# An encoder block on eight cores: no barrier ahead of the up units, the first exponential moved to the front of a slot, the scaling of x1 on GpSimd, and earlier tiles for part two

### What does this kernel compute?

```python
def encoder_layer(x, c, ...):                       # run on x_prompt (8 x 2048) and x_sample (2 x 8192), width 1024
    sh1, sc1, g1, sh2, sc2, g2 = split(silu(c) @ w_ada + b_ada, 6)
    h = rmsnorm(x, norm1_g) * (1 + sc1) + sh1
    q, k, v, u = split(h @ w_in, [512, 1024, 1536])
    a = neighborhood_attention(rmsnorm(q), rmsnorm(k), v, rpb)   # 8 heads of 64, 8 x 16 window on a 64-wide grid
    p = multiscale_pool(u, w_pool, pool_scale)
    x = x + g1 * (concat(a, p) @ w_out)             # "x1" in the kernel
    h = rmsnorm(x, norm2_g) * (1 + sc2) + sh2       # "xn2", then "h2T" in the kernel
    up = dwconv3(h @ w_up, conv_w, conv_b)
    gate, val = split(up, 2)
    y = (silu(gate) * val) @ w_down
    return x + g2 * y
```

### Which lines change?

The barrier goes; TensorE runs up unit 0 between the last two transposes of the output tiles, and units 0, 1 and 2 wait for what they need of the PSUM banks and h2T. Only the last pair of output tiles uses banks 4 and 7 for its transposes, and VectorE modulates a pair one tile earlier. Part two's halo tile becomes output tile 12 of 17. In the slots with an output tile, ScalarE does the head's first exponential ahead of the denominators, the sum of squares after the second exponential, and GpSimd scales x1. The load of weight block 4 is issued when GpSimd reaches unit 3. Part two's x tiles 3 and 4 have buffers of their own and are loaded with the first three; its five early tiles are taken up at down steps 5, 10, 15, 20 and 25 behind the up units where they were at 2, 8, 14, 20 and 26, and the ones of the value tile are written during the down steps.

```diff
 def out_order(part):
-    return list(range(16)) + [16] * part
+    return list(range(12)) + [16] * part + list(range(12, 16))
...
-    return [[2 * m, 2 * m + 1] for m in range(8)] + [[16]] * part
+    if part == 0:
+        return [[2 * m, 2 * m + 1] for m in range(8)]
+    return [[2 * m, 2 * m + 1] for m in range(6)] + [[12], [13, 14], [15, 16]]
...
-def tr_banks(pr):
-    return (4, 7) if pr in (5, 7) else (0, 1)
+def tr_banks(part, pr):
+    return (4, 7) if pr == NPAIR[part] - 1 else (0, 1)
...
+        xe = [af32(10 + 4 * i, [1024]) for i in range(2)]
...
-        PRO = [DN_LAG + FUNITS - 32 + 6 * t for t in range(5)]
+        PRO = [FUNITS + 5 + 5 * t for t in range(5)]
+        def x_tile(part, t):
+            if part == 1 and t in (3, 4):
+                return xe[t - 3], l_xe[t - 3], 16
+            before_t = sum(1 for k in range(t) if k % 3 == t % 3 and not (part == 1 and k in (3, 4)))
+            return xt[t % 3], l_xt[t % 3], 16 * (x_use[part][t % 3] + before_t + 1)
-        def stage_barrier(eng, k):
-            eng.drain().then_inc(stage, 1)
-            eng.wait_ge(stage, 4 * k)
...
```

TensorE:

```diff
-                    pe.wait_ge(a_xn2, o0 + m + 1)
+                    if m < 8:
+                        pe.wait_ge(g_xn2, 8 * part + m + 1)
+                    else:
+                        pe.wait_ge(a_xn2, 8 * part + m - 7)
...
-                stage_barrier(pe, 1 + part)
+                transposes2(NS[part] - 2)
...
                         if i % 4 == 0:
                             pe.wait_ge(l_wup[n % 5], 16 * (wup_use[part][n % 5] + n // 5 + 1))
+                        if i == 0:
+                            pe.wait_ge(d_evac2, r0_ + NPAIR[part] - 1)
+                        if i == 1:
+                            pe.wait_ge(d_x1, o0 + NS[part])
+                        if i == 2:
+                            pe.wait_ge(d_evac2, r0_ + NPAIR[part])
...
+                        if i == 0:
+                            transposes2(NS[part] - 1)
```

ScalarE and VectorE:

```diff
-                    if tail >= 1:
-                        x1_sum(tail - 1)
+                    if 0 <= tail < 8:
+                        probs(4 * sl.head)
                     if last.head is not None:
                         den_ln(last.head)
                     if last.qk is not None:
                         head_rstd(last.qk)
-                    if tail >= 1:
-                        x1_ln(tail - 1)
                     if last.head is not None:
                         den_exp(last.head)
-                    if tail >= 1:
-                        x1_rstd(tail - 1)
-                    if sl.head is not None:
+                    if sl.head is not None and tail < 0:
                         probs(4 * sl.head)
...
                         probs(4 * sl.head + 1)
                     if tail >= 1:
-                        x1_scale(tail - 1)
+                        x1_sum(tail - 1)
+                        x1_ln(tail - 1)
+                        x1_rstd(tail - 1)
...
-                for n in range(8, NS[part] + 3):
-                    if n < NS[part]:
-                        add_x1(n)
+                for n in range(8, NS[part]):
+                    add_x1(n)
...
-                    m = n - 3
...
-                stage_barrier(dve, 1 + part)
+                    m = n - 2
+                    pr = pair_of(part, m)
+                    if m >= 7 and OPAIRS[part][pr] == [12]:
+                        halo_columns()
+                    elif m >= 7 and m == OPAIRS[part][pr][-1]:
+                        modulate2(pr, range(8))
+                modulate2(NPAIR[part] - 1, range(8))
```

GpSimd and the transfer queue:

```diff
+                def keep_xn2(n):
+                    k = 8 + n % 8
+                    pool.wait_ge(a_rstd2, o0 + n + 1)
+                    pool.tensor_scalar(out=xn2[n % 4], in0=x1[n % 8], scalar1=stat[:, k * 2 + 1:k * 2 + 2],
+                                       scalar2=None, op0=ALU.mult).then_inc(g_xn2, 1)
...
-                else:
-                    pool.wait_ge(p_up, FUNITS)
-                    pool.memset(vaug[:, :, :, 64:128], 1.0).then_inc(g_ones, 1)
-                    pool.wait_ge(d_dn, 32)
...
+                    if si >= base[-1] + 1:
+                        keep_xn2(si - base[-1] - 1)
...
+                keep_xn2(7)
                 pool.wait_ge(p_PV, s0 + NUNIT)
...
-                pool.wait_ge(stage, 4 * (1 + part))
-                load_up(part, 4)
...
+                    if k == 3:
+                        pool.wait_ge(st_x1[0], 16 * stx(part, NS[part] - 1, 0))
+                        load_up(part, 4)
...
+                    if part == 0 and k == FUNITS + 8:
+                        pool.memset(vaug[:, :, :, 64:128], 1.0).then_inc(g_ones, 1)
...
+                for t in pre:
+                    if t + 3 > 4 * part:
+                        sp.wait_ge(g_xn, n0 + (t if part == 0 or t > 2 else 2) + 1)
                         load_xt(part, t + 3)
...
                     if part == 0 and k == 150:
-                        for t in range(3):
+                        for t in range(5):
                             load_xt(1, t)
-                    if part == 0 and k + 1 in PRO[0:2]:
-                        t = PRO.index(k + 1) + 3
-                        sp.wait_ge(g_xn, NT[0] + t - 2)
-                        load_xt(1, t)
```

More of the change, by code:

```diff
@@ L359, in out_bank, with tr_before @@
     return 2 if n < 8 or n % 2 == 0 else 5
-def tr_banks(pr):
-    return (4, 7) if pr in (5, 7) else (0, 1)
-def tr_before(pr):
-    return max((p for p in range(pr) if tr_banks(p) == tr_banks(pr)), default=None)
+def tr_banks(part, pr):
+    return (4, 7) if pr == NPAIR[part] - 1 else (0, 1)
+def tr_before(part, pr):
+    return max((p for p in range(pr) if tr_banks(part, p) == tr_banks(part, pr)), default=None)
 NPAIR = [8, 9]
@@ L558, in build_nc @@
         G = abf(141, [GSLOTS, 256])
-        cg = [af32(165 + i, [256]) for i in range(3)]
+        cg = [af32(166.75 + i, [256]) for i in range(3)]
         cv = [af32(174 + i, [256]) for i in range(3)]
@@ L575, in hbuf, with pT2 @@
             return w[:, :, 0:64 * n].rearrange("p k (h r x) -> p k h r x", h=4, x=16)
-        def pT2(pr, kc):
-            b = tr_banks(pr)[kc // 4]
+        def pT2(part, pr, kc):
+            b = tr_banks(part, pr)[kc // 4]
             return bank(b).bitcast(BF16).rearrange("p (k t) -> p k t", k=4)[:, kc % 4, :]
@@ L592, in build_nc @@
         d_setup = sem("d_setup")
-        stage = sem("stage_done")
         l_win = [sem("l_win0"), sem("l_win1")]
         l_wpool = sem("l_wpool")
+        l_xe = [sem("l_xe%d" % i) for i in range(2)]
         l_mpool = sem("l_mpool")
@@ L641, in build_nc @@
         d_x1 = sem("d_x1")
+        g_xn2 = sem("g_xn2")
         d_hcat = sem("d_hcat")
@@ L682, in build_nc, with stx @@
         wup_use = [[0] * 5, [9, 9, 9, 9, 8]]
-        PRO = [DN_LAG + FUNITS - 32 + 6 * t for t in range(5)]
-        x_use = [[0] * 3, [6, 5, 5]]
+        def stx(part, n, slot=None):
+            slot = n % 8 if slot is None else slot
+            return sum(1 for p in range(part + 1) for m, s in enumerate(out_order(p))
+                       if s < 16 and m % 8 == slot and (p < part or m <= n))
+        PRO = [FUNITS + 5 + 5 * t for t in range(5)]
+        x_use = [[0] * 3, [6, 5, 5]]
+        def x_tile(part, t):
[3 more added lines that the diff above has]
+            return xt[t % 3], l_xt[t % 3], 16 * (x_use[part][t % 3] + before_t + 1)
         tab_use = [[0] * 3, [11, 11, 10]]
-        def stage_barrier(eng, k):
-            eng.drain().then_inc(stage, 1)
-            eng.wait_ge(stage, 4 * k)
         def pe_program():
@@ L905, in transposes2 @@
                             pe.wait_ge(d_qk, q0 + len(QK[part]))
-                        elif tr_before(pr) is not None:
-                            pe.wait_ge(d_evac2, r0_ + tr_before(pr) + 1)
+                        elif tr_before(part, pr) is not None:
+                            pe.wait_ge(d_evac2, r0_ + tr_before(part, pr) + 1)
                         else:
@@ L913, in transposes2 @@
                                 pe.wait_ge(d_hcat, 1)
-                    pe.wait_ge(a_xn2, o0 + m + 1)
+                    if m < 8:
+                        pe.wait_ge(g_xn2, 8 * part + m + 1)
+                    else:
+                        pe.wait_ge(a_xn2, 8 * part + m - 7)
                     M = 128 if order[m] < 16 else 2
                     for kc in range(8):
-                        ins = pe.transpose(pT2(pr, kc)[:, pos * 128:pos * 128 + M],
+                        ins = pe.transpose(pT2(part, pr, kc)[:, pos * 128:pos * 128 + M],
                                            xn2[m % 4][0:M, kc * 128:(kc + 1) * 128], ident[0:M, 0:M])
@@ L992, in pe_program @@
                 outputs(4 * last.head + 3)
-                for n in range(8, NS[part] + 2):
-                    if n < NS[part]:
-                        out_half(n, 0)
-                        out_half(n, 1)
+                for n in range(8, NS[part]):
```

(44 more changed lines are left out.)

### What does the profiler show before the change?

The page is one execution under the profiler, slowest core; times in us unless marked ns, Lnnn a source line. Parts: engine busy times, 40 slices in busy tenths (PEclk is TensorE's granted clock), DMA queues, the critical chain, the costliest instruction groups (busy, mean ns, idle before and its releaser), DMA issues.

```text
span 1808.7 us, 38257 instructions; the slowest of 8 cores (1797.4 to 1808.7 us)
## 1 busy us (share of the span) xinstructions
PE 1615.0 (89%) x11678; PEld 1011.7 (56%) x11678; DVE 1149.9 (64%) x2482; ACT 969.2 (54%) x2058; POOL 592.0 (33%) x616
## 2 busy tenths in 40 slices
PE   0599979878989999999876999997889999999997
PEld 0354435435767777777533544443467777777773
DVE  0346756656867777777533587766478777777771
ACT  1256756665644444444415578767656444444440
POOL 5232104001534434443443311220044343443432
PEclk9999999999999999999998999999989999999999
DMA  9996697867979943346443133566655343434311
GB/s 179 195 184 144 138 252 256 276 214 183 161 158 176 258 151 128 130 167 219 124 160 131 55 121 112 174 229 204 234 183 163 133 141 118 142 139 142 128 60 70
DMA packets 107003, 295.29 MB, mean 163 GB/s; under 512 B 9106, under 2 KB 35890, under 8 KB 106548
## 3 DMA queue, kind: packets, MB, share of 16 engines
q0 software_dynamic: 58080, 129.25, 31.3%
q1 hardware_dynamic: 48724, 163.59, 27.3%
HBM read 279.43 MB, written 55.07 MB: 185 GB/s over the span
## 4 chain that ended last, share of the span: by engine, by line
PE 69%; DMA 9%; DVE 9%; issue 7%; ACT 4%; POOL 1%; another core or an unknown queue 1%; DVEq 0%; ACTq 0%; SPq 0%; POOLq 0%
PE ps L1019 29%; PE ps L1035 15%; PE ps L760 6%; PE ps L742 5%; PE ps L894 4%; DMA s_arena<-w_ada 3%; DMA s_arena<-rpbT 3%; DVE s_arena L1509 2%; PE ps L791 2%; DMA s_arena<-w_up 2%; DVE s_arena L1489 2%; PE ps L829 1%; DVE s_arena L1382 1%; DVE s_arena L1374 1%; PE ps L813 1%
## 5 line engine op out<-in xcount | busy, mean ns | idle before, releaser
L1019 PE MATMUL ps<-s_arena 128*128 128x258 bf16 x5632 | 681.5, 274 | 14.2 <-DVEq L688 6.7
L1019 PEld LDWEIGHTS ps<-s_arena 128*128 128x128 bf16 x5632 | 546.2, 98 | 163.0 <-issue 30.1
L1489 DVE SCALAR_TENSOR_TENSOR s_arena<-ps,s_convw,s_arena 128x256 f32<-128x256 f32 x704 | 336.6, 478 | 162.5 <-ACT s_arena L1239 160.1
L1239 ACT ACTIVATE s_arena<-ps,s_convb,s_convw 128x256 f32<-128x256 f32 x352 | 198.7, 564 | 442.4 <-PE ps L1019 442.4
L1652 POOL TENSOR_TENSOR s_arena<-s_arena 128x256 bf16<-128x256 f32 x352 | 255.4, 726 | 516.7 <-ACT s_arena L1251 457.4
L1492 DVE SCALAR_TENSOR_TENSOR s_arena<-ps,s_convw,s_arena 128x256 f32<-128x256 f32 x704 | 340.4, 484 | 74.5 <-DVE s_arena L1489 1.4
L1035 PE MATMUL ps<-s_arena 128*128 128x512 bf16 x1408 | 362.2, 383 | 15.8 <-DVE s_arena L1509 11.8
L1035 PEld LDWEIGHTS ps<-s_arena 128*128 128x128 bf16 x1408 | 135.8, 98 | 136.9 <-issue 39.7
L1565 POOL TENSOR_SCALAR s_arena<-s_arena,s_stat 128x1024 bf16<-128x1024 f32 x37 | 105.1, 2841 | 277.3 <-ACT s_stat L1074 277.3
L1243 ACT ACTIVATE s_arena<-ps,s_convb,s_convw 128x256 f32<-128x256 f32 x352 | 195.9, 556 | 0.0
L1111 ACT ACTIVATE s_arena<-ps 128x360 bf16<-128x360 f32 (+3 forms) x256 | 132.5, 527 | 94.2 <-DVE ps L1357 67.4
(11 more groups left out here) (94 smaller groups left out, 1396.9 us busy)
## 6 DMA issues: line engine op xcount, KB each, us to landing
s_arena<-wup_s POOLq DMA_DIRECT2D x74, 1024.0 KB, 5.9
s_arena<-rpbT SPq DMA_DIRECT2D x64, 640.0 KB, 6.1
s_arena<-xs SPq DMA_DIRECT2D x37, 512.0 KB, 5.6
s_arena<-xp SPq DMA_DIRECT2D x32, 512.0 KB, 7.4
x<-s_arena SPq DMA_DIRECT2D x32, 512.0 KB, 4.2
s_arena<-x SPq DMA_DIRECT2D x32, 512.0 KB, 4.2
s_arena<-w_up POOLq DMA_DIRECT2D x14, 1024.0 KB, 17.0
s_arena<-w_ada POOLq DMA_DIRECT2D x8, 1024.0 KB, 50.3
```

The costliest lines, as they stand in the source:

```text
L1019: ins = pe.matmul(bank(2 * st_ + which)[:, 0:258], lhsT=wup2[n % 5][:, kc, which * 256 + j % 2 * 128: which * 256 + j % 2 * 128 + 128], rh ...
L1239: act.activation(out=cg[st_], in_=bank(2 * st_)[:, 1:257], func=AF.Identity, scale=cw[:, jj, 1:2], bias=convb[:, jj:jj + 1]).then_inc(a_ct ...
L1489: dve.scalar_tensor_tensor(out=buf, in0=bank(2 * st_ + w)[:, 0:256], scalar=cw[:, ch, 0:1], in1=buf, op0=ALU.mult, op1=ALU.add).then_inc(d ...
```

### What were the times without the change?

| | |
|---|---|
| time, median of 3 | 1810.46 us (1806.38 to 1814.28) |
| the profiled execution | 1809.72 us, span 1808.7 us on its slowest core, cores 1797.4 to 1808.7 us |
| TensorE matmul | 1615.0 us busy, 89% of the span |
| VectorE | 1149.9 us, 64% |
| ScalarE | 969.2 us, 54% |
| GpSimd | 592.0 us, 33% |
| chain that ended last | TensorE 69%, DMA 9%, VectorE 9%, issue 7%, ScalarE 4% |
| up matmuls (L1019) | 681.5 us busy |
| down matmuls (L1035) | 362.2 us busy |

### What was predicted before the run?

TensorE was taken to bound the kernel, waiting for others where the change acts; terms of 10 + 9 + 5 + 1 + 6 = 31 us gave a forecast of 1780 us, range 1766 to 1796.

### Did it help?

The kernel now needs 0.54% less time.

The changed kernel took 1804.18 us (median of 13 runs) beside 1814.28 us of the kernel before in the same series: a ratio of 0.9946, 95% interval 0.9934 to 0.9958. The gain is 10 us, where 31 us were forecast, and the time lies above the range.

The account below looks back on a forecast made before the run.

Parts of the forecast that it names:

- Slots with an output tile: Slots of heads: TensorE's 0.82 us wait for an exponential shrinks, about 0.6 us in each of 16 slots, 10 us.
- Start of the up units, part one: Units 0 and 1 run during the last tile: 4.5 us, but block loads set the pace later, so 1 us counted.
- Change of parts: Between part one and part two: three transposes wait for GpSimd, later down steps give it time, 6 us gained.
- Output tiles without heads: Transposes' waits of 4.14 and 4.51 us for a modulation done one tile late both go, 9 us gained.
- Start of the up units, part two: Units 0 and 1 run while the last tile is finished; unit 2 starts about where unit 0 did, 5 us.
- The ones and the x tile behind them: Early ones free ScalarE, which then waits 10.53 us for an x tile whose load has not moved: they bring nothing.
- The way to the other side: Late block 4 and single transpose bank pair cost some 10 us a part, VectorE-bound slots give nothing: near 1815 us.

Follow-up runs that it names:

- run 5: Not a run label: the text says that on two cores of each run, 5 of 298 matmul records are missing.

### Why was the prediction wrong?

It forecast 1780 us, 31 us less; measured were 10 us less (ratio 0.9946, 0.9934 to 0.9958). The main cause of the measured outcome: the output tiles behind the heads and the early start of the up units do give 20 us (4.8 + 4.3 us in part one, 7.4 + 3.5 us in part two, means of eight cores of one profiled execution), but part one's 9.1 us of that were nearly all taken back by the weight loads, 7.6 us, and the two other terms of the forecast, 16 us, came to a gain of 1 us at the change of parts and a loss of 2 us in the slots, where TensorE lost 6 us to a lower clock. Added up over the stages the forecast was 19 us too good: the slots are 12 us of that, the change of parts 5 us, the weight loads 4 us and the starts of the up units 2 us, while the output tiles gave 4 us more than forecast. With three give-backs undone together (the scaling of x1 back on ScalarE, weight block 4 of part one issued early, GpSimd's early normalisations taken ahead of the sums of y with the ones written late) the kernel took 0.9860 of the time before, 24 us less.

**Slots with an output tile (forecast 10 us).** The step took the 0.82 us that TensorE waited for a head's first exponential as time to be had once that exponential stood in front and the scaling of x1 had left ScalarE, about 0.6 us in each of 16 slots. It measured a loss of 1.3 and 0.4 us. Two things failed. First, the wait went, from 9.7 to 2.3 us of waits for exponentials in part one's slots, but the path through a slot goes on: the scaling on GpSimd, 2.84 us where ScalarE took 1.15 us, put three waits of 1.67 us in front of the transposes. The forecast counted the scaling as ScalarE's gain and never as a longer way to the transposes. TensorE's idle time in the slots fell by 1.8 and 2.5 us, 4 us in all and not 10. Second, the forecast took TensorE's own time as fixed. For the same matmuls its busy time rose by 3.1 and 2.9 us, as 9.5 and 9.9 us of the slots ran at 1.2 instead of 2.4 GHz, before 2.6 and 3.5 us: 13 us more in all at half the clock, and 6 us more of busy time. So the clock took back more than the waits gave.

With the scaling put back on ScalarE and the exponential in front, the slots took 58.5 and 58.4 us, 2 us less than in the changed kernel (1.5 us of it busy time) and 0.7 and 1.9 us less than before the change. With the exponential put back and the scaling on GpSimd they took 59.5 and 60.3 us, as before. So the early exponential is worth at most 2 us a part and not 5, and only with the scaling on ScalarE; GpSimd's scaling costs about 2 us a part behind the early exponential and 0.4 us or less without it. What makes the clock fall stays open: it is not the idle time as such, as the kernel with the late exponential and the scaling on GpSimd idles 10.5 and 10.9 us and has a clock close to that before the change (3.3 and 4.2 us at 1.2 GHz).

**Start of the up units, part one (forecast 1 us net).** The step took the early start as 4.5 us, put the loss to the weight loads at 3.5 us, and left part one's gain in the output tiles, counted elsewhere, untouched by them. The start was sized rightly (4.3 us), the loss was not: unit 36, the first of weight block 9, came 79.3 us behind unit 2 instead of 71.7 us. What the step missed is that this stretch ends about as long after the first issue as 10.5 MB of weights take, 76.9 us before and 75.8 us after (means of eight cores), so that whatever TensorE gains ahead of it is lost unless the issue comes earlier too. The issues did not: they hang on the products of units 0 to 3 on GpSimd. The first one stood 5.2 us ahead of unit 2 before and 3.5 us behind it after, and the DMA share between 435 and 445 us was 0.61 where it had been 1.00. With block 4 alone issued at 398 us instead of 444 us the stretch fell to 72.5 us; in four other runs with the late issue it was 76.9 to 78.6 us. That the loss is the transfers' is therefore shown; that the transfers' rate itself could be better was not tried. The Trainium skill, page "DMA: Bandwidth & Descriptors", section "Anatomy of one DMA — SWDGE (gpsimd) path", fits a transfer issued from GpSimd as 2.0 us plus its bytes at 436 GB/s; an estimate by that page for the 22 million bytes that are read here as float32 would be about 50 us, and the trace, with 73 to 79 us on the single cores, differs, so the measurement decides.

**Change of parts (forecast 6 us).** The step had the right waits, three transposes behind GpSimd's normalisations (6.1 us before), and the wrong remedy: it held that later down steps give GpSimd time. They were 5.1 us after the change, and the stage lost 1.1 us of its 50.9 us. The trace shows the fifth tile's row statistics ready 8 us before its normalisation began: in GpSimd's order it stands behind a sum of y that itself waits for a VectorE product. With the normalisations taken four down steps earlier in that order, and the write of the ones later, the waits went and the stage took 43.7 us. The write of the ones, which lies between the first two normalisations, had been a candidate; moved away by itself it gave 0.7 us.

**Output tiles without heads (forecast 9 us).** Right in its mechanism, and undersized: 4.8 and 7.4 us. The wait for the late modulation went from 4.14 us to 0.24 us in part one and from 4.51 us to nothing in part two, and the waits that the single pair of transpose banks brought are 0.24 us each. TensorE's idle time fell by 3.4 and 4.4 us, close to the forecast; the other 1.3 and 2.9 us are busy time, as 3.4 and 7.7 us of this stretch ran at 1.2 GHz before and none after. That part was not forecast and is luck.

**Start of the up units, part two (forecast 5 us).** Right in its mechanism, 3.5 us in size: unit 0 waits another 2.63 us for a modulation, and unit 2 another 0.97 us.

**The ones and the x tile behind them (forecast nothing).** ScalarE waited 11.30 us for the x tile, before 10.53 us, and the 264.6 us up to part two's first output tile became 265.4 us.

**The way to the other side** that the forecast named, a late block 4 and slots that give nothing back because VectorE bounds them, is in part what happened: both came, without the 10 us a part that would have made the kernel slower. The reason that it gave for the slots is not what the traces show: in part one on the slowest core VectorE is busy for 39 of 59 us there and waits for ScalarE itself (10.5 us), and what rose is TensorE's busy time.

### What carries over to other kernels?

A stage that waits for transfers at its end is timed from the first issue and not from the first product: before the overlap of what stands ahead is counted as gain, look at the DMA share there, and move the issue with it. A wait on the path is worth only what the next wait behind it leaves, so follow the chain one engine further and price the work moved to another engine at that engine's duration. Compare busy times as well as waits: here the same matmuls took 3 us a part more in the slots, and 1 to 3 us a part less behind them, as the granted clock changed with the order of the work. An engine that works in order may hold an operation back whose inputs have long been there: compare when the input was ready with when the instruction began.

### What did the runs show of the hardware?

The slots with an output tile, part one / part two, means of eight cores (busy: TensorE's matmuls; on two cores of each run 5 of 298 matmul records are missing):

| us | length | TensorE busy | idle | at 1.2 GHz |
|---|---|---|---|---|
| before the change | 59.1 / 60.2 | 48.7 / 49.1 | 10.5 / 11.1 | 2.6 / 3.5 |
| changed: first exponential in front, scaling on GpSimd | 60.4 / 60.6 | 51.7 / 52.0 | 8.7 / 8.6 | 9.5 / 9.9 |
| changed, scaling back on ScalarE | 58.5 / 58.4 | 50.2 / 50.5 | 8.2 / 7.9 | 5.4 / 6.3 |
| changed, first exponential back in its place | 59.5 / 60.3 | 49.0 / 49.4 | 10.5 / 10.9 | 3.3 / 4.2 |

One core before the change, whose slots of part one ran at the full clock (columns: stretch, its length, busy time of PE, PEld, DVE, ACT and POOL, granted clock, DMA share, GB/s):

```profile
331.50:389.50 58.00, 47.66 (x298) 22.76 (x299) 38.68 (x74) 40.54 (x81) 0.00 (x0) 1.00 0.75 246
```

The clock also differs between cores with the same waits. The same slots on two cores of the changed kernel, with the same waits for GpSimd (5.0 us in three) and 299 matmuls on TensorE each:

```profile
325.50:384.70 59.20, 50.86 (x299) 23.41 (x300) 39.05 (x73) 35.55 (x74) 20.69 (x8) 0.94 0.65 222
```

```profile
331.00:394.50 63.50, 54.99 (x299) 24.51 (x300) 39.12 (x74) 35.75 (x74) 20.67 (x8) 0.87 0.62 207
```

The difference of 4.3 us goes with the mean granted clock, 0.94 and 0.87, that is with how much of the stretch ran at 1.2 instead of 2.4 GHz: TensorE's busy time is 4.1 us longer for the same work. On the slowest core the half product that follows a 1.67 us wait took 3.35 us and the next one 1.90 us; the first lies in a stretch at 1.2 GHz (granted clock 0.50):

```profile
371.00:373.00 2.00, 2.00 (x6) 0.70 (x6) 2.00 (x6) 1.64 (x5) 0.01 (x1) 0.50 0.81 311
```
